# Scaling the attention probabilities on VectorE in place of GpSimd

**Profiler page.** One profiled execution on the slowest core, in us unless ns is written; L12 is line 12 of the kernel. 1 busy time (PEld: TensorE's weight loads), 2 busy tenths in 40 slices (PEclk: granted clock), 3 DMA queues, 4 the chain that ended last, 5 costly groups with the idle time before them and its releaser, 6 DMA issues.

```text
span 2003.5 us, 34174 instructions
## 1 busy us (share of the span) xinstructions
PE 1939.9 (97%) x11717; PEld 1849.1 (92%) x11717; DVE 1561.8 (78%) x2253; ACT 1096.8 (55%) x2088; POOL 368.0 (18%) x350
## 2 busy tenths in 40 slices
PE   6889999999998999999999999999999999999997
PEld 6789888888886899999999899999999999999997
DVE  6868678688797878788878977787768877766776
ACT  7665675665656555555556645444445544444443
POOL 2436555456573001000000101000000100000000
PEclk9999999999999999999999999999999999999999
DMA  6877796887865987778867866567658855555553
GB/s 192 233 231 227 216 299 197 245 254 215 249 207 159 314 264 246 225 227 269 271 219 263 303 214 200 172 196 227 222 178 258 288 176 176 174 174 175 174 176 121
DMA packets 368591, 442.16 MB, mean 221 GB/s; under 512 B 24641, under 2 KB 298593, under 8 KB 368449
## 3 DMA queue, kind: packets, MB, share of 16 engines
q1 hardware_dynamic: 366560, 434.64, 70.0%
q0 software_dynamic: 1888, 5.67, 0.8%
HBM read 346.00 MB, written 94.32 MB: 220 GB/s over the span
## 4 chain that ended last, share of the span: by engine, by line
PE 76%; DVE 10%; issue 5%; ACT 3%; POOL 3%; DMA 2%; SPq 0%; POOLq 0%; DVEq 0%; ACTq 0%
PE results L2223 21%; PE tail L2223 15%; PE scores_a L2223 15%; PE results L1971 10%; PE aux L2223 9%; PE scores_a L1971 3%; DVE w_lo L1467 2%; DVE hn_lo L1619 1%; DVE xc L1527 1%; DVE w_lo L1629 1%; PE aux L1987 1%; PE aux L2104 1%; DMA hn_raw<-h_scratch 1%; POOL xrow L950 1%; PE tail L2024 1%
## 5 line engine op out<-in xcount | busy, mean ns | idle before, releaser
L1111 ACT ACTIVATE w_hi<-w_raw 128x512 fp32r<-128x512 f32 (+1 forms) x424 | 299.6, 729 | 335.3 <-PE results L2223 163.4
L1629 DVE TENSOR_TENSOR w_lo<-w_raw,w_hi 128x512 fp32r<-128x512 f32 (+1 forms) x424 | 342.3, 826 | 20.8 <-ACT w_hi L1111 20.2
L2223 PE MATMUL results<-hn_hi,w_hi 128*128 128x348 f32 x576 | 187.5, 326 | 6.1 <-ACT held L1374 1.9
L2223 PE MATMUL results<-hn_hi,w_lo 128*128 128x348 f32 x576 | 185.7, 322 | 0.0
L2223 PE MATMUL results<-hn_lo,w_hi 128*128 128x348 f32 x576 | 185.7, 322 | 0.0
L1012 ACT ACTIVATE w_hi<-raw 128x1024 fp32r<-128x1024 f32 x110 | 115.8, 1058 | 121.0 <-PE results L1971 80.9
L1467 DVE TENSOR_TENSOR w_lo<-raw,w_hi 128x1024 fp32r<-128x1024 f32 x110 | 145.6, 1327 | 44.6 <-ACT w_hi L1012 44.5
L2223 PE MATMUL scores_a<-hn_hi,w_hi 128*128 128x348 f32 x480 | 155.8, 325 | 0.1
L2223 PE MATMUL scores_a<-hn_hi,w_lo 128*128 128x348 f32 x480 | 154.9, 323 | 0.0
L2223 PE MATMUL scores_a<-hn_lo,w_hi 128*128 128x348 f32 x480 | 154.6, 322 | 0.0
L1845 DVE TENSOR_TENSOR hcur<-tail,hcur 128x696 f32<-128x696 f32 x96 | 84.7, 882 | 59.2 <-PE tail L2223 58.9
(11 more groups left out here) (310 smaller groups left out, 5677.8 us busy)
## 6 DMA issues: line engine op xcount, KB each, us to landing
w_raw<-s_raw SPq DMA_DIRECT2D x120, 512.0 KB, 4.0
w_raw<-in_w_up SPq DMA_DIRECT2D x144, 256.0 KB, 3.9
w_raw<-in_w_down SPq DMA_DIRECT2D x144, 256.0 KB, 3.5
w_lo<-s_scratch SPq DMA_DIRECT2D x72, 512.0 KB, 4.1
w_hi<-s_scratch SPq DMA_DIRECT2D x144, 256.0 KB, 3.5
raw<-in_w_in SPq DMA_DIRECT2D x70, 512.0 KB, 5.2
s_raw<-xrow SPq DMA_DIRECT2D x46, 512.0 KB, 5.3
s_scratch<-w_lo SPq DMA_DIRECT2D x36, 512.0 KB, 5.1
```

Source lines behind the costliest of these rows:

```text
L1111: nc.scalar.activation(ring(w2_hi, u, ks[0], len(ks)), raw_slots(u, ks[0], len(ks)), ACT.Copy)\
L1629: nc.vector.tensor_tensor(w2_lo[u.s][:, PHYS[ks[0]]:PHYS[ks[0]] + len(ks), :], raw_slots(u, ks[0], len(ks)), ring(w2_hi.bitcast(F32), u, k ...
L2223: last = nc.tensor.matmul(out, w, x, start=start and part == 0, stop=stop and part == 2, skip_group_check=True)
```

**Starting point.**

| what | us |
|---|---|
| time, median of 3 runs (lowest to highest) | 2006.46 (2006.26 to 2007.01) |
| profiled execution, its time | 2005.62 |
| profiled execution, its span | 2003.5 |
| PE busy in the span | 1939.9 (97%) |
| DVE (VectorE) busy | 1561.8 (78%) |
| ACT (ScalarE) busy | 1096.8 (55%) |
| POOL (GpSimd) busy | 368.0 (18%) |
| POOL busy with the multiplication of the probabilities, L974, 33 times | 33.9 |

**Reference program.**

```python
def sink_attend(q, k, v, mask, sinks):
    logits = jnp.einsum('bnqkgd,bnskd->bnkgqs', q, k).astype(jnp.float32) * (HEAD_DIM ** -0.5)
    ...
    probs = jax.nn.softmax(jnp.concatenate([logits, sink], axis=-1), axis=-1)[..., :-1]
    out = jnp.einsum('bnkgqs,bnskd->bnqkgd', probs.astype(v.dtype), v)

def block(x, ...):
    z = rmsnorm(x, norm_mix_g) @ w_in
    attn_out, nk, nv = attn_prompt(q, k, v, attn_sinks)     # q, k, v, u, gt are columns of z
    lru_h, nconv, nh = rglru_branch(u, ...)
    h = x + jnp.concatenate([attn_out, jax.nn.gelu(gt) * lru_h], axis=-1) @ w_out
    y = h + jnp.square(jax.nn.relu(rmsnorm(h, norm_ffn_g) @ w_up)) @ w_down
```

**Modification.** The multiplication of the probabilities by the reciprocal is taken from GpSimd's program and put into VectorE's, behind the reciprocal and a wait for it. GpSimd waits for the probabilities only in rounds behind which it makes sums. The count of self-waits of VectorE in a block of the loop rises by seven.

```diff
-CHAIN1 = 38
+CHAIN1 = 45
...
                 make_sums(blk, "scan")
-                for r, (_, qn, _, nk) in enumerate(blk.rounds):
-                    pool.wait_ge(share_done, blk.before(7, 5) + r + 1)
-                    m = slice(0, 2 * qn)
-                    share = soft[m, r % 2, 3, :].rearrange("p (a o) -> p a o", o=1).to_broadcast([2 * qn, 4, nk])
-                    nc.gpsimd.tensor_tensor(prob[m, r % 2, :, :nk], prob[m, r % 2, :, :nk], share, ALU.mult).then_inc(probs_done, 1)
+                for r in range(len(blk.rounds)):
+                    if r in SUM_MADE[blk.kind]:
+                        pool.wait_ge(probs_done, blk.before(7, 5) + r + 1)
                     make_sums(blk, r)
...
             def share(blk, r):
-                _, qn, _, _ = blk.rounds[r]
+                _, qn, _, nk = blk.rounds[r]
                 s, m = r % 2, slice(0, 2 * qn)
                 dve.wait_ge(exp_done, blk.before(7, 5) + r + 1)
                 link(nc.vector.tensor_tensor(soft[m, s, 2, :], soft[m, s, 2, :], soft[m, s, 4, :], ALU.add))
-                nc.vector.reciprocal(soft[m, s, 3, :], soft[m, s, 2, :]).then_inc(share_done, 1)
+                link(nc.vector.reciprocal(soft[m, s, 3, :], soft[m, s, 2, :]))
+                part = soft[m, s, 3, :].rearrange("p (a o) -> p a o", o=1).to_broadcast([2 * qn, 4, nk])
+                nc.vector.tensor_tensor(prob[m, s, :, :nk], prob[m, s, :, :nk], part, ALU.mult).then_inc(probs_done, 1)
```

More of the change, by code:

```diff
@@ L415, in build_program @@
         scores_ready, bound_done, exp_done = sem("scores_ready"), sem("bound_done"), sem("exp_done")
-        share_done, sink_set = sem("share_done"), sem("sink_set")
+        sink_set = sem("sink_set")
         probs_done, pT_ready, pT_copied = sem("probs_done"), sem("pT_ready"), sem("pT_copied")
```

**Effect.** The edit hardly moved the run time (+0.20%).

The changed kernel takes 2011.05 us (median of 20 runs, 2008.83 to 2016.0), against 2006.74 us for the kernel before in the same comparison (20 runs, 2003.41 to 2010.59). The ratio is 1.0020, with a 95% interval of 1.0014 to 1.0026: slower by 4.3 us. The profiled execution took 2011.24 us, with a span of 2009.3 us.

A forecast was written before the change was run, and what follows sets the result against it. TensorE was taken to bound the rounds nearly everywhere. About 2.5 us won in the first block, 0.5 us won and 1 us lost in the last gave 2 us won, so 2004.5 us; range 2000.5 to 2009 us.

The forecast's parts named there:

- The costs on VectorE: Each of 33 rounds: multiplication about 0.65 us, wait on the reciprocal 0.1 us, so VectorE gets 0.75 us more.
- the return: Small operation behind the reciprocal, no longer held up by GpSimd: 0.33 us a round falls away where no weight sums follow.
- The net of about 0.4 us a round: VectorE's added work less what comes back: about 0.4 us more in a round, some 3 us a block.
- The step that failed in the middle blocks: Three middle blocks: VectorE, idle over 1 us in every second round, should absorb its added work.
- The step that failed in the first block: First block: probabilities come sooner, TensorE's 2.2 us wait should go; about 2.5 us won.
- For the last block: Last block: 0.5 us won; about 1 us lost, as VectorE also normalises the second phase's input and TensorE waits for it.
- The way to the other side that was named: VectorE becomes the rounds' bound, 0.2 us paid in each of 33, little won: about 2011 us; slower by over 0.2%: chance 0.14.

**Why the prediction was wrong.**

The forecast was 2 us won, no change beyond 0.2%, in a range that ended at 2009.0 us; 4.3 us were lost. By the profiled executions the difference lies in all blocks: some 3.5 us in the first (2.5 us won was forecast, 1.0 us lost came), 2.3 in the three middle blocks (none was forecast) and 0.7 in the last (0.5 forecast, 1.2 came). The main cause: on VectorE the multiplication (0.69 us) and the wait on the reciprocal in front of it (0.13 us) stand in a loop that runs once a round from the reciprocal over the next bound (VectorE), ScalarE's exponentials and its `mix_hi` (the high part of the attention's output) back to VectorE and its next reciprocal; on GpSimd it ran beside that loop. With no multiplication on any engine the third turn of the first block took 3.62 us and the kernel 2000.57 us; with GpSimd's 3.98 us and 2006.8 us; with VectorE's 4.37 us and 2011.05 us; with VectorE's made twice 5.09 us and 2030.88 us. That the work added ahead of the bound lengthens the turn is shown by this; that the longer turns alone make up the 4.3 us isn't (last point).

- The costs on VectorE were right. For the multiplication 0.65 us was estimated, for the wait 0.1 us; 0.69 and 0.13 us were measured. So was the return, the small operation of the bound no longer held up by GpSimd: it fell from 0.53 to 0.16 us in a turn of the first block, and its 32 executions in full tiles from 17.7 to 6.5 us in all. The net of about 0.4 us a round is what the gaps show, 3.98 to 4.37 us.
- The return has a rule behind it. The Trainium skill, in "SBUF — State Buffer", section "Who interferes with whom", says that a VectorE instruction with two inputs in SBUF contends with a GpSimd instruction that reads SBUF, and that issue order decides which of the two waits. The trace agrees: that two-input operation on 4 elements a partition took 0.53 us beside GpSimd's multiplication, as the kernel before shows below, and 0.16 us with the multiplication left out, while the reduction in front of it, with its one input in PSUM, took 0.66 us in both.

```profile
93.69 0.66 DVE L1544 TENSOR_REDUCE soft<-aux 128x4 f32<-128x512 f32 x1
94.38 0.53 DVE L1545 SCALAR_TENSOR_TENSOR soft<-soft,sink 128x4 f32<-128x4 f32 x1
```

- The step that failed in the middle blocks: "The middle blocks should absorb this, VectorE being idle there over 1 us in every second round." The idle time was read as room. It is the loop's own wait: VectorE waits for ScalarE, which had waited for VectorE's bound, and both move together. When the multiplication was made twice on VectorE, this idle stretch stayed at 1.38 us, and the third turn of the first block grew by the full added 0.73 us (4.37 to 5.09 us). In the first middle block the six turns went from 25.86 to 27.16 us, 4.53 us on average, more than the 4.42 us that TensorE needs for such a round (219.45 to 223.87 us, from one piece of the projection to the next, in the run with the multiplication behind the bound). The three middle blocks lost 1.0, 0.6 and 0.6 us.
- The step that failed in the first block: the gain there, put at 2.5 us, rested on TensorE's wait of 2.2 us for GpSimd, taken for GpSimd being busy with weight sums. It wasn't. GpSimd had been idle for 0.31 us and itself waited for the reciprocal, as its row in the kernel before shows:

```profile
86.86 0.61 POOL L974 TENSOR_TENSOR prob<-prob,soft 128x256 f32<-128x256 f32 x1 [0.31 <-DVE soft L1554]
```

  A faster multiplication can't remove a wait for what comes ahead of it: 2.0 us of it remained, while the block's four turns grew from 14.81 to 16.32 us. The first block lost 1.0 us.
- For the last block 0.5 us won and 1 us lost were forecast, 0.5 us lost in net; 1.2 us were lost up to the first piece of the projection behind the last round. Both terms had about the right size: TensorE's wait for the probabilities fell from 0.9 to 0.5 us, and that for VectorE's low parts rose from 2.8 to 3.8 us. What the forecast didn't have is TensorE's clock: the last product with the values, behind a wait of 2.3 us in both kernels, took 1.12 us in place of 0.65 us, at a granted clock of 0.50 in place of 1.00. Nor did it read what the wait for VectorE was made of: in these rounds VectorE itself waited 4.8 us for transfers of the second phase's input before, and 2.4 us after, so part of its added work was taken up there (the turn with the first of these waits fell from 7.22 to 6.59 us).
- The way to the other side that was named, VectorE becoming the bound of the rounds at 0.2 us in each of 33, about 2011 us, is close to what came. In the middle blocks it wasn't VectorE's load that did it: with the same load, the multiplication moved behind the bound, the six turns of the first middle block took 25.30 us, fewer than before. So its closeness is in part luck: the middle blocks lost 2.3 us, the first and the last 1.0 and 1.2 us, each for reasons of its own. The kernel with the multiplication behind the bound lost 1.6 us in its middle blocks in place of 2.3 us, and still took 2009.44 us, its interval overlapping that of the change: TensorE waited 6.9 us for the later probabilities, and in the first block its clock fell behind the longest of these waits. How the loss divides between later bounds, TensorE's waits and its clock stays open.

**What to carry to other kernels.**

Idle time of an engine is room only if nothing that the engine does earlier sets when the idle time ends; follow the wait around, and if it comes back to the same engine, added work lengthens every turn. A wait for something that doesn't move with the engine's own work is room: in the last block VectorE's first wait for a transfer ended 15.1 us behind an instruction just ahead of the rounds (the copy of the carry) before the change and 15.2 us behind it after, and the wait shrank from 3.0 to 1.9 us. An engine that does an operation slower (1.04 us against 0.69 us) but beside such a loop can be the better place for it. Where a wait names an engine, look at what that engine was itself waiting for before a gain is put down to making it faster.

**What the runs showed of the hardware that wasn't expected.**

TensorE's clock fell inside the first block of the changed kernel, and earlier than before in the last. Busy times in stretches of 4 us of the first block, of PE, PEld, DVE, ACT and POOL, then PE's granted clock, the share of the DMA engines and GB/s:

```profile
84.00:88.00 4.00, 2.29 (x18) 2.05 (x16) 3.79 (x10) 1.50 (x10) 3.33 (x4) 1.00 0.00 0
88.00:92.00 4.00, 3.69 (x21) 3.27 (x22) 2.56 (x9) 2.71 (x11) 0.00 (x0) 0.65 0.84 185
92.00:96.00 4.00, 4.00 (x31) 3.13 (x30) 3.42 (x10) 2.67 (x12) 0.00 (x0) 0.92 1.09 270
```

Behind a wait of 2.0 us the granted clock was 0.65 and then 0.92, part of the time the lower of its two levels (1.2 GHz of 2.4). The kernel before had a wait of 2.2 us at the same place, and its clock stayed at 1.00. With the multiplication behind the bound the wait was 3.0 us and the clock 0.56 and 0.59 in the same two stretches; the second gap of that block was then 5.84 us. With the multiplication made twice the clock stayed at 1.00 there. With the multiplication left on GpSimd and the bound reduced twice, the wait was 2.3 us and the clock 0.70 and 0.50. So the fall doesn't follow the length of the wait alone, nor the order of the times. In the changed kernel it isn't the cause of the loss in the first block: the gaps there are the same 4.37 us during and after it. With the multiplication behind the bound it does cost time, in that gap of 5.84 us.

In the last block the clock is part of the loss. The last product with the values, before and after:

```profile
645.02 0.65 PE L2024 MATMUL tail<-pT,vrow 128*64 128x256 f32 x4 [2.30 <-DVE mix_lo L1559]
```

```profile
649.97 1.12 PE L2024 MATMUL tail<-pT,vrow 128*64 128x256 f32 x4 [2.31 <-DVE mix_lo L1559]
```

The wait in front is the same. Before, the clock stayed at 1.00 up to the end of this product and was 0.50 from 646.7 to 648.7 us, in the projection behind it; after, it was 0.75 during the wait already and 0.50 from there to 654.1 us. So 0.5 us of the 1.2 us lost in this block is this one product at the lower clock, and most of the 0.4 us lost behind the rounds comes in the projection right behind it (the second addition of its results starts at 653.15 us before, 658.93 us after, 5.8 us apart). These are the profiled executions; how often the clock falls so in others isn't known.
